# Zero-padding the 16-row meta chunk to full 128-row matmuls in attention's value products and in the m-LSTM

## The diff under test

Matmuls that had 16 contraction rows or 16 stationary columns in attention's values and in the m-LSTM's scores and sums take 128 of both. The buffers get rows for it, and what would be read there is set to zero first: the 112 added rows of the meta values (`Vm`), all of `diffT` (the turned attention weights), the meta chunk of `MV` (the m-LSTM's values), and the meta chunk of `pw` (its weights). The load of the meta chunk of `MV` goes last of nine and waits for the clearing. Results in added output rows are not read.

```diff
-    Vm = low_map("Vm", [N_META, HALF])
+    Vm = low_map("Vm", [P, HALF])
...
+        sp.wait_ge(Vm_clear, 1)
+        sp.dma_start(Vm[0:N_META, :], zv_rows[0, 0:N_META, :]).then_inc(V_loaded[0], 16)
...
+        nc.gpsimd.memset(Vm[:], 0.0).then_inc(Vm_clear, 1)
...
         pool.wait_ge(zT_done, 2 * HEADS + 1)
+        nc.gpsimd.memset(MV[:, 0, :, 0:HD], 0.0).then_inc(e["mv_clear"], 1)
         step(nc.gpsimd.memset(MV[:, :, :, HD:HD + 1], 1.0))
...
             for k in range(NC5):
-                n = P if k < 4 else N_META
-                mm = pe.matmul(banks(6, R)[:, h * HD:(h + 1) * HD], diffT[i % 2][0:n, k, 0:R],
-                               v_rows(g, (k + 1) % NC5)[0:n, h * HD:(h + 1) * HD], start=(k == 0), stop=(k == 4))
+                mm = pe.matmul(banks(6)[:, h * HD:(h + 1) * HD], diffT[i % 2][:, k, :],
+                               v_rows(g, (k + 1) % NC5)[:, h * HD:(h + 1) * HD], start=(k == 0), stop=(k == 4))
...
+            if i == 0:
+                act.wait_ge(diff_clear, 2)
...
+            if s == 0:
+                for x in diffT:
+                    nc.vector.memset(x[:], 0.0).then_inc(diff_clear, 1)
...
-        for c in range(NZ):
+        for c in [*range(1, NZ), 0]:
+            if c == 0:
+                sp.wait_ge(e["mv_clear"], 1)
...
             for at, a, b in HALVES:
-                mm = pe.matmul(banks(SCORES[n % 2], R)[:, at:at + b - a], MQK[:, HEADS + h, g, t:t + R], MQK[:, h, g, a:b],
+                mm = pe.matmul(banks(SCORES[n % 2])[:, at:at + b - a], MQK[:, HEADS + h, g, t:t + P], MQK[:, h, g, a:b],
                                start=True, stop=True)
...
-                    mm = pe.matmul(banks(SUMS[n % 3], R)[:, d * (HD + 1):(d + 1) * (HD + 1)],
-                                   pw[u % 2][0:CROWS[s], s, at:at + R],
-                                   MV[0:CROWS[s], zc(g, s), h], start=(s == over[0]), stop=(s == over[-1]))
+                    mm = pe.matmul(banks(SUMS[n % 3])[:, d * (HD + 1):(d + 1) * (HD + 1)],
+                                   pw[u % 2][:, s, at:at + P],
+                                   MV[:, zc(g, s), h], start=(s == over[0]), stop=(s == over[-1]))
...
+        dve.wait_ge(e["cy_ready"], 2 * HEADS)
+        for x in pw:
+            step(nc.vector.memset(x[:, 0], 0.0))
         dve.wait_ge(e["col_ready"], 1)
```

More of the change, by code:

```diff
@@ L196, in build @@
         mv_loaded, mix_loaded = sem("mv_loaded"), sem("mix_loaded")
+        mv_clear = sem("mv_clear")
         spr = [Map(nc, base, A_W + 8 * T * i, A_S)(f"spr{i}", [P, 2 * T]) for i in range(2)]
@@ L340, in project @@
     lam_exp = sem("lam_exp")
+    Vm_clear, diff_clear = sem("Vm_clear"), sem("diff_clear")
     act_step, dve_step, pool_step = (e[k] for k in "act_step dve_step pool_step".split())
@@ L480, in _ @@
             sp.wait_ge(z_stored[i], 16 * (NZ // 3))
-        sp.dma_start(Vm[:], zv_rows[0, 0:N_META, :]).then_inc(V_loaded[0], 16)
+        sp.wait_ge(Vm_clear, 1)
+        sp.dma_start(Vm[0:N_META, :], zv_rows[0, 0:N_META, :]).then_inc(V_loaded[0], 16)
         for g in range(G):
```

## What the kernel has to compute

```python
# differential attention, per head
s = jnp.einsum('bhjqd,bhjkd->bhjqk', qblk, k)
p = jax.nn.softmax(s, axis=-1)
a = p[:, :, 0] - lam * p[:, :, 1]
out = jnp.einsum('bhqk,bhkd->bhqd', a, v)

# m-LSTM, per head and direction (here within one chunk)
S = jnp.einsum('bhtd,bhsd->bhts', qc, kc) * W
num = jnp.einsum('bhts,bhsd->bhtd', S, vc) + ...
den = jnp.sum(S, axis=-1) + ...
h = num / jnp.maximum(jnp.abs(den), jnp.exp(-m_t))[..., None]
```

## Where the time went without the edit

| what | value |
|---|---|
| time, median of 3 runs | 2423.65 us (2422.94 to 2424.41) |
| span of the profiled execution | 2418.8 us |
| TensorE matmul busy | 2324.4 us, 96% of the span |
| VectorE busy | 1899.7 us, 79% |
| ScalarE busy | 1714.1 us, 71% |
| GpSimd busy | 285.6 us, 12% |
| TensorE's share of the chain that ended last | 89% |

### Its profile

How to read it: one execution, slowest core, us unless ns; L and a number is a source line. 1 busy time by engine, 2 the same in 40 slices (tenths; PEclk the granted TensorE clock), 3 DMA queues, 4 the chain that set the end, 5 groups by cost and what they waited for, 6 DMA issues and landing times.

```text
span 2418.8 us, 52274 instructions
## 1 busy us (share of the span) xinstructions
PE 2324.4 (96%) x22135; PEld 2169.7 (90%) x22135; DVE 1899.7 (79%) x2187; ACT 1714.1 (71%) x2414; POOL 285.6 (12%) x221
## 2 busy tenths in 40 slices
PE   8999999989799499999999999999999999999997
PEld 5778888877587499999999999999999999999997
DVE  5626666436523898999989999899999998999986
ACT  7324444356532488888888888888888888888885
POOL 3322121233210000000000000000000000000000
PEclk9999999999899699999999999999999999999999
DMA  4112111232233699999999999999999999999993
GB/s 130 35 63 85 46 47 43 81 121 72 91 118 116 250 335 369 367 353 367 361 356 379 354 367 363 351 383 348 367 367 352 380 350 365 370 352 369 362 353 132
DMA packets 337373, 633.05 MB, mean 262 GB/s; under 512 B 12653, under 2 KB 66061, under 8 KB 337013
## 3 DMA queue, kind: packets, MB, share of 16 engines
q1 hardware_dynamic: 329476, 611.47, 71.0%
q0 software_dynamic: 7664, 18.25, 3.7%
HBM read 603.72 MB, written 25.89 MB: 260 GB/s over the span
## 4 chain that ended last, share of the span: by engine, by line
PE 89%; DVE 4%; issue 4%; ACT 2%; DMA 1%; POOL 1%; POOLq 0%; ACTq 0%; DVEq 0%
PE ps L1970 40%; PE ps L1994 20%; PE ps L646 5%; PE ps L1641 4%; PE ps L668 4%; PE ps L740 4%; PE ps L1269 3%; PE ps L717 2%; PE ps L1253 2%; PE ps L685 1%; PE ps L2006 1%; PE ps L704 1%; PE ps L1663 1%; PE ps L1945 1%; POOL w_lo L547 0%
## 5 line engine op out<-in xcount | busy, mean ns | idle before, releaser
L2128 DVE TENSOR_TENSOR wlo<-raw,whi 128x2048 bf16<-128x2048 f32 (+1 forms) x436 | 962.8, 2221 | 50.7 <-ACT whi L2034 46.7
L2034 ACT ACTIVATE whi<-raw 128x2048 fp32r<-128x2048 f32 (+1 forms) x436 | 804.9, 1859 | 35.2 <-PE ps L1994 35.2
L1970 PE MATMUL ps<-xx,whi 128*128 128x264 f32 x4512 | 594.4, 287 | 4.6 <-DVE xx L2179 4.6
L1970 PEld LDWEIGHTS ps<-xx,whi 128*128 128x128 f32 x4512 | 560.2, 189 | 4.8 <-DVE xx L2179 4.8
L1994 PE MATMUL ps<-hx,whi 128*128 128x264 f32 x2256 | 300.7, 288 | 0.0
L1970 PE MATMUL ps<-xb,wlo 128*128 128x132 bf16 x4512 | 297.1, 220 | 0.0
L1994 PEld LDWEIGHTS ps<-hx,whi 128*128 128x128 f32 x2256 | 281.9, 188 | 0.0
L1970 PEld LDWEIGHTS ps<-xb,wlo 128*128 128x128 bf16 x4512 | 266.8, 97 | 7.2
L2128 DVE TENSOR_TENSOR wlo_last<-raw,whi_last 128x2048 bf16<-128x2048 f32 (+1 forms) x108 | 240.3, 2225 | 11.2 <-ACT whi_last L2034 10.8
L2044 ACT ACTIVATE low<-ps 128x264 f32<-128x264 f32 x352 | 137.8, 392 | 114.5 <-PE ps L1970 104.5
L2034 ACT ACTIVATE whi_last<-raw 128x2048 fp32r<-128x2048 f32 (+1 forms) x108 | 201.3, 1864 | 8.7 <-PE ps L1994 8.7
(11 more groups left out here) (242 smaller groups left out, 3544.8 us busy)
## 6 DMA issues: line engine op xcount, KB each, us to landing
raw<-in_w_gate SPq DMA_DIRECT2D x80, 2048.0 KB, 13.2
raw<-in_w_up SPq DMA_DIRECT2D x80, 2048.0 KB, 10.9
raw<-in_w_down SPq DMA_DIRECT2D x64, 2048.0 KB, 11.1
raw<-in_w_down SPq DMA_DIRECT2D x32, 1536.0 KB, 8.5
raw<-in_w_gate SPq DMA_DIRECT2D x16, 1024.0 KB, 9.4
raw<-in_w_up SPq DMA_DIRECT2D x16, 1024.0 KB, 11.9
vw<-in_w_in SPq DMA_DIRECT2D x28, 256.0 KB, 2.9
w<-in_w_in SPq DMA_DIRECT2D x12, 512.0 KB, 5.3
```

The costliest lines, as they stand in the source:

```text
L1970: mm = pe.matmul(banks(b + i)[:, 0:width], w[:, k, i * P:(i + 1) * P], x[:, k], start=(first and k == 0), stop=(not first and k == KD - 1) ...
L2034: nc.scalar.activation(shaped(whi[n % R_SPLIT], u), unit_raw(raw, ex, u), ACT.Copy).then_inc(hi_ready, 1)
L2128: nc.vector.tensor_tensor(shaped(wlo[n % R_SPLIT], u), unit_raw(raw, ex, u), shaped(whi[n % R_SPLIT], u).bitcast(F32), ALU.subtract).then_ ...
```

## Expected

The prediction took TensorE to bound both changed stages: 5.5 us off in attention plus 9 in the m-LSTM, less 1 for clearings and start, about 13.5 us off. It predicted 2410 us, range 2404 to 2419.

## Timing with the edit

Faster: a run takes 1.1% less time than it did.

The changed kernel takes 2397.95 us (median of 4 runs, 2396.97 to 2398.68) against 2424.03 us for the kernel before on the same chip: a ratio of 0.9894, 95% interval 0.988 to 0.9908, about 26 us faster. The forecast was 14 us, and the time lies 6 us under the low end of the range.

The account below looks back on a forecast made before the run.

Parts of the forecast that it names:

- TensorE bounds both stages; what it gains comes off the end: Attention and m-LSTM: TensorE busy 217.47 of 224 us and 98.93 of 99 us, so its gains shorten the kernel.
- The mixture, not the number of matmuls, is what costs: Both stages: matmul count and moving columns stay; the gain is no 16-row or 16-column matmul among full ones.
- Attention: 0.17 us for each unit, 5.5 us in all: Attention's values: 16-row pair takes 0.42 us against a 0.25 share; 40 units give 6.8 us, taken as 5.5.
- The m-LSTM: twelve records in 1.5 us, 9 us in all: m-LSTM sums: 1.73 us falls to about 1.5, a five-unit cycle 13.2 to 11.95; eight cycles 10 us, taken as 9.
- The allowance of 1 us for waits that surface as the steps shorten: m-LSTM: 9 us taken where eight cycles give back 10, for waits surfacing on VectorE.
- The row of 16-column sums: m-LSTM: the 1.52 us counted in the 13.2 us cycle of five units before the change.
- The clearings, 1 us: Two on GpSimd, four on VectorE, half to one us each; 1 us charged for attention's filling and the m-LSTM's start.
- The other side: Rival: extra belongs to switching products and weight loads of any height; padding gains nothing, about 2426 us; within 0.2% given 0.10.

## Afterwards

### Why the forecast had the right sign and half the size

**The cause of the outcome.** The kernel became 26 us faster because its matmuls no longer change shape so often on TensorE, not because full matmuls are faster than short ones. Where contraction rows (128 against 16) or stationary columns (128 against 16) changed between two matmuls, the next weight load, which puts the stationary operand in place, was not hidden under the matmul before, and added about 0.2 us with 128 stationary columns and 0.1 us with 16. With the meta chunk's contraction at 96 rows in place of 128 the kernel took 2397.57 us against 2421.99 us for the kernel before on the same chip, the whole gain; at 64 rows 2422.48, none of it. Adding a 16-row matmul to 32 units of the m-LSTM beside the one that was there cost 5.7 us; the same instructions apart from each other, with two more changes of shape, cost 15.2 us.

The Trainium skill's page "TensorEngine Tiling (Array Packing)" states under "Key Properties" that "Changing tiling mode (not just tile) drains the TensorE", and lists modes of 128, 64 and 32 rows under "Available Configurations". If a matmul runs in the lowest mode that holds its rows, which no run here shows directly, 96 rows belong to the full-height mode and 64 rows don't, and the times agree, 2397.57 against 2422.48 us; here a change showed 0.20 us into 128 columns and 0.10 us into 16.

**TensorE bounds both stages; what it gains comes off the end.** Right for most steps. The chain of waits was 10.5 us earlier at the end of attention, another 13.0 us earlier at the start of the output projection, and unchanged behind it. The exceptions: seven of attention's 40 units, where TensorE waits behind the values anyway before the next scores or transposes, gained nothing, and two places of the m-LSTM waited longer than before (below).

**The mixture, not the number of matmuls, is what costs.** Right, and shown by the pair of kernels with one more 16-row matmul, above. What counts is how often the shape changes, not how many short matmuls there are.

**The two terms that failed.** The forecast took 5.5 us for attention, where 10.5 came off, and 9 us for the m-LSTM, where 13.0 came off. Both were priced by the same step: the rows of full matmuls next to short ones were taken for the undisturbed pace, and so each of them hid a part of the cost.

**Attention: 0.17 us for each unit, 5.5 us in all.** A step's values and their passage into the fill (the projection matmuls put behind them) took 1.40 us before and 1.04 after, 0.36 us less. Of the 40 units 23 gained this, the eight of the meta chunk 0.15 to 0.26 us each, the last two 0.67 together and seven nothing; all values together fell from 60.3 to 49.8 us. The forecast looked for the extra in the 16-row pair alone and took the eight full records ahead of it, 0.98 us, as the undisturbed pace. They weren't: from their start to the start of the pair it is 0.89 us after the change. When a weight load is exposed, one part of the delay shows in the trace ahead of the changed matmul's start (0.316 us between starts in place of 0.222 from scores to sums) and the other behind it (0.214 in place of 0.112), so it is spread over the group in front and the group itself; and the passage has two changes, in and out.

**The m-LSTM: twelve records in 1.5 us, 9 us in all.** The forecast's pace was 0.12 to 0.13 us for a record. The rows of the kernel before that give such a pace (0.98 us for eight records in attention, 1.52 for twelve of 16 columns) held exposed loads; without them it is 0.112, and twelve take 1.34 us. A cycle of five units fell from 13.19 to 11.15 us and not to 11.95, 16.3 us in eight cycles; 13.0 came off. The allowance of 1 us for waits that surface as the steps shorten was right in kind and small in size: about 1.4 us was lost at the first output transposes, where two steps took 3.27 and 3.48 us in place of 2.67, and 0.5 us in a longer wait ahead of the last ones. The last six units' sums gave about 1 us less than the cycle's rate, half of it a new wait of 0.46 us and the rest since no scores stand between them and fewer changes can be saved; 0.4 us more is missing since the first sums started later.

**The row of 16-column sums.** Their 1.52 us for twelve records is not the price of an unmixed unit. It holds two changes of shape as well, cheaper ones, since a weight load with 16 stationary columns lasts 0.09 us and not 0.19.

**The clearings, 1 us.** In the sum they are small, as expected. In attention the first values came 13.94 us after the first scores, 13.95 before the change. The m-LSTM's first sums came 108.9 us after the end of attention against 108.5 before. GpSimd's clearing of the meta chunk of `MV` took 0.52 us and fell ahead of a wait for a DMA of over 4 us; VectorE's two of 0.60 us each fell between its last convolution and its first weights.

**The other side.** The forecast's rival was a cost of all switches between products, whatever their height, which would have left 2426 us. The full-height kernel took 2397.95 us and refutes it: its switches between scores and sums cost nothing. At 64 rows nothing came off (2422.48 us against 2421.99), so the height is what decides.

**The columns.** The forecast didn't part rows from columns. With the columns alone padded the kernel took 2425.31 us against 2421.99, slightly slower: in attention a unit of the meta chunk then changes rows at 0.19 us a time in place of 0.09, and its values took 62.4 us in all against 60.3. With the rows alone padded it took 2402.66 us, and the columns give their few microseconds only on top of that.

### What to carry to other kernels

Where TensorE is the bound, count the places at which consecutive matmuls change shape, not the small matmuls. Here a change of contraction rows between 128 and 16 or 64 counted, and one of stationary columns between 128 and 16; a change between 128 and 96 rows didn't. Each costs the length of the next weight load, here 0.2 us with fp32 weights of 128 columns, more than a whole record of 128 moving columns (0.112 us). Zero rows that bring a ragged chunk to the full height cost TensorE nothing more, as a 16-row record takes the same 0.11 us as a full one. If they can't be had, put the short matmuls next to each other. And when a row is to be the undisturbed price, take it from a stretch without any change of shape.

### What the runs showed of the hardware

- Padding from 16 to 64 contraction rows gave nothing, from 64 to 96 everything: sums of 1.73 us at 16 rows, steps of 2.62 us at 16 and at 64, and steps of 2.23 us at 96 and at 128.
- A change of stationary columns alone, with 128 rows in both, exposes a load as well: 0.10 us from 128 to 16 columns and 0.20 us back, beside weight loads of 92 and 192 ns.
- An fp32 record with 128x129 moving elements follows the one before after 0.112 us when shapes agree, though its own weight load lasts 0.19 us: in these stretches weight loads run under the matmuls ahead of them.
